# Second block of a two-block model: 20 of the 22 gate and up tiles of each layer as seven half products (Strassen's scheme in Winograd's form)

### What does this kernel compute?

```python
def hybrid_layer(h, ...):
    ...
    h = layer_norm(ALPHA * h + mix, ln1_g, ln1_b)

    a = jnp.einsum('bld,df->blf', h, w1)
    b = jnp.einsum('bld,df->blf', h, w3)
    y = jnp.einsum('blf,fd->bld', jax.nn.silu(a) * b, w2)
    return layer_norm(ALPHA * h + y, ln2_g, ln2_b)

def second_block(x, meta, ...):
    h = jnp.concatenate([jnp.broadcast_to(meta[None].astype(x.dtype), (Bsz, N_META, D_MODEL)), x], axis=1)
    h = layer_norm(h, ln_emb_g, ln_emb_b)
    ...
    for l in range(DEPTH_2):          # 2 layers, D_MODEL 1024, D_FF 2816
        h = hybrid_layer(h, ...)
    return h[:, N_META:]
```

### What does the change do?

A tile's 1024 x 256 weights are cut into four blocks: upper or lower 512 rows, gate or up columns. The stream is cut likewise: upper or lower 512 channels, first or second half of the tokens (264 or 256 each). The eight products of a block and a half stream become seven, each of 4 chunks and three terms, 84 matmuls of 264 (or 256) columns a tile, each product in a PSUM bank of its own. The four weight sums of a tile are made by GpSimd (three into the ring slot that follows the unit's, one in place), the four stream sums once a layer by VectorE from a stream that GpSimd puts together, and the high and low parts of all sums by ScalarE and VectorE. Seven additions of VectorE a tile put the products together. The first two tiles of a layer stay as they were; the second of them no longer runs side by side with the first. A tile now takes two slots of the ring. The residual of the down product is no longer put together by VectorE, as GpSimd has done it.

```diff
+        PLAIN = 2
+        SEVEN = [HALF_F - PLAIN, HALF_F]
...
+        PRODUCT_BANK = [[vbank[q], vbank[q + 1], abank[0], abank[1], abank[2], abank[3], vbank[2 - q]] for q in FIRST_V]
...
+            plain = PLAIN if g == 0 else 0
+            UNITS += [[("w_ffn1_2", P * i, P, 0), ("w_ffn3_2", P * i, P, 0)] for i in range(plain)]
+            USED += [(VL, "fu0", i) for i in range(plain)]
+            SEVEN_U.append(len(UNITS))
+            for s in range(SEVEN[g]):
+                i = HALF_F * g + plain + s
+                UNITS += [[("w_ffn1_2", P * i, P, 0), ("w_ffn3_2", P * i, P, 0)], []]
+                USED += [(None, 7 * seven_before(0, g, s) + 4, 0), (None, 7 * seven_before(0, g, s) + 7, 0)]
             DOWN_U.append(len(UNITS))
...
+                def weight_steps(g, s):
+
+                    n, k = SEVEN_U[g] + 2 * s, KC // 2
+                    raw_w, made = unit_view(l, n, False, wring), pair_view(l, n, False, wring)
+                    w11, w12, w21, w22 = raw_w[:, 0:k, 0:P], raw_w[:, k:KC, 0:P], raw_w[:, 0:k, P:2 * P], raw_w[:, k:KC, P:2 * P]
+                    pool.wait_ge(loaded2[unit_slot(l, n)], 16 * unit_loads(l, n))
+                    l_, n_ = unit_before(l, n + 1)
+                    plan, stage, i = USED[n_]
+                    if plan is None:
+                        pool.wait_ge(pair_filled, 7 * seven_before(l_, 0) + stage)
+                    else:
+                        pool.wait_ge(v_filled, plan.layer(l_).count(stage, i))
+                    link(pool.tensor_tensor(made[:, 0], w21, w22, ALU.add))
+                    pool.tensor_tensor(w21, w11, w21, ALU.subtract).then_inc(weight_sums, 1)
+                    link(pool.tensor_tensor(made[:, 1], made[:, 0], w11, ALU.subtract))
+                    pool.tensor_tensor(made[:, 2], w12, made[:, 1], ALU.subtract).then_inc(weight_sums, 1)
+
+                weight_steps(0, 0)
+                wide = S if l == LAYERS - 1 else L2
+                for c in range(KC):
+                    pool.wait_ge(h_low, KC * norm_index(l, 0) + c + 1)
+                    pool.tensor_tensor(X[:, c, 0:wide], h_lo[:, c, 0:wide], h_hi[:, c, 0:wide], ALU.add).then_inc(part_set, 1)
+                for g in range(2):
+                    for s in range(1 - g, SEVEN[g]):
+                        weight_steps(g, s)
...
+                def pair_gate(g, s):
+
+                    n = SEVEN_U[g] + 2 * s
+                    act.wait_ge(loaded2[unit_slot(l, n)], 16 * unit_loads(l, n))
+                    act.activation(unit_view(l, n, True)[:, :, 0:P].bitcast(FR), unit_view(l, n, False, wring)[:, :, 0:P], ACT.Copy)
+
+                def pair_up(g, s):
+
+                    n = SEVEN_U[g] + 2 * s
+                    act.wait_ge(weight_sums, 2 * seven_before(l, g, s) + 1)
+                    act.activation(unit_view(l, n, True)[:, :, P:2 * P].bitcast(FR), unit_view(l, n, False, wring)[:, :, P:2 * P], ACT.Copy).then_inc(w_high, 1)
+
+                def pair_made(g, s):
+
+                    n = SEVEN_U[g] + 2 * s
+                    act.wait_ge(weight_sums, 2 * seven_before(l, g, s) + 2)
+                    act.activation(pair_view(l, n, True).bitcast(FR), pair_view(l, n, False, wring), ACT.Copy).then_inc(w_high, 1)
+
+                norm(ALl, 0, norm_index(l, 0), colsL[:, LN1B:LN1B + KC], h_hi, last, lambda: pair_gate(0, 0))
+                pair_up(0, 0)
+                pair_made(0, 0)
+                wide, hw = (S, S // 2) if last else (L2, HW)
+                for i in (3, 2, 1, 0):
+                    act.wait_ge(part_sum, step_count(l, 4))
+                    act.activation(steps_hi[:, i, :, 0:hw].bitcast(FR), steps_f[:, i, :, 0:hw], ACT.Copy).then_inc(gate_step, 1)
 
                 def hidden_high(g, n):
-                    act.wait_ge(v_freed, VLl.count(f"fu{g}", n))
+                    if g == 0 and n < PLAIN:
+                        act.wait_ge(v_freed, VLl.count("fu0", n))
+                    else:
+                        act.wait_ge(part_sum, part_count(l, g, n - (PLAIN if g == 0 else 0), 8))
                     act.activation(hid_hi[:, n, 0:S if last else L2].bitcast(FR), hidden[:, n, 0:S if last else L2], ACT.Copy).then_inc(hid_high, 1)
 
+                def gate_half(g, s, k):
+
+                    n = (PLAIN if g == 0 else 0) + s
+                    act.wait_ge(part_sum, part_count(l, g, s, 6 * k + 1))
+                    x = hidden[:, n, hw * k:hw * k + hw]
+                    act.activation(x, x, ACT.Silu).then_inc(gate_step, 1)
+
+                def first_product(g, s):
+
+                    u = seven_before(l, g, s)
+                    act.wait_ge(pair_filled, 7 * u + 1)
+                    if s >= 1 or g == 1:
+                        act.wait_ge(part_sum, part_count(l, g, s, 2 - 8))
+                    act.activation(part1[:, 0:hw], vbank[FIRST_V[l]][:, 0:hw], ACT.Copy).then_inc(gate_step, 1)
+
                 for g in range(2):
-                    for n in range(HALF_F):
-                        weights_high(l, FFN_U[g] + n + 3)
-                        act.activation(cols(hidden[:, n, :], last), bank(take(f"fg{g}", n), last), ACT.Silu).then_inc(a_freed, 1)
-                        if n >= 1:
+                    if g == 0:
+                        for n in range(PLAIN):
+                            act.activation(cols(hidden[:, n, :], last), bank(take("fg0", n), last), ACT.Silu).then_inc(a_freed, 1)
+                        for n in range(PLAIN):
+                            hidden_high(0, n)
+                    first_n = PLAIN if g == 0 else 0
+                    for s in range(SEVEN[g]):
+                        n, more = first_n + s, s + 1 < SEVEN[g]
+                        if s >= 1:
+                            gate_half(g, s - 1, 1)
+                        first_product(g, s)
+                        if more:
+                            pair_gate(g, s + 1)
+                        if s >= 1:
                             hidden_high(g, n - 1)
+                        gate_half(g, s, 0)
+                        if more:
+                            pair_up(g, s + 1)
+                            pair_made(g, s + 1)
+                        else:
+                            weights_high(l, DOWN_U[g])
+                            weights_high(l, DOWN_U[g] + 1)
...
+                def pair_low(g, s, kind):
+
+                    n, u = SEVEN_U[g] + 2 * s, seven_before(l, g, s)
+                    if kind == "made":
+                        dve.wait_ge(w_high, LU * l + n + 2)
+                        dve.tensor_tensor(pair_view(l, n, False).bitcast(FR), pair_view(l, n, False, wring), pair_view(l, n, True), ALU.subtract).then_inc(w_low, 1)
+                        return
+                    which = slice(0, P) if kind == "gate" else slice(P, 2 * P)
+                    dve.wait_ge(w_high, LU * l + n + 1)
+                    dve.wait_ge(weight_sums, 2 * u + 2)
+                    cut = dve.tensor_tensor(unit_view(l, n, False)[:, :, which].bitcast(FR), unit_view(l, n, False, wring)[:, :, which], unit_view(l, n, True)[:, :, which], ALU.subtract)
+                    if kind == "gate":
+                        cut.then_inc(w_low, 1)
+
+                def both_low(g, s):
+
+                    pair_low(g, s, "up")
+                    pair_low(g, s, "gate")
+
+                both_low(0, 0)
+                pair_low(0, 0, "made")
+                wide, hw = (S, S // 2) if last else (L2, HW)
+                dve.wait_ge(part_set, SETS * (l + 1))
+                x11, x21, x12, x22 = (X[:, 4 * k:4 * k + 4, hw * t:hw * t + hw] for t in range(2) for k in range(2))
+                made = [steps_f[:, i, :, 0:hw] for i in range(4)]
+                dve.tensor_tensor(made[0], x12, x11, ALU.subtract).then_inc(part_sum, 1)
+                dve.tensor_tensor(made[2], x22, x12, ALU.subtract).then_inc(part_sum, 1)
+                dve.wait_ge(part_sum, step_count(l, 1))
+                dve.tensor_tensor(made[1], x22, made[0], ALU.subtract).then_inc(part_sum, 1)
+                dve.wait_ge(part_sum, step_count(l, 3))
+                dve.tensor_tensor(made[3], x21, made[1], ALU.subtract).then_inc(part_sum, 1)
+
+                def steps_low(j):
+
+                    i = 3 - j
+                    dve.wait_ge(gate_step, step_high_count(l, j + 1))
+                    dve.tensor_tensor(steps_lo[:, i, :, 0:hw].bitcast(FR), made[i], steps_hi[:, i, :, 0:hw], ALU.subtract).then_inc(part_sum, 1)
+
+                steps_low(0)
+                steps_low(1)
...
+                def part(g, s, k):
+
+                    u = seven_before(l, g, s)
+                    n = (PLAIN if g == 0 else 0) + s
+                    low_half, high_half = hidden[:, n, 0:hw], hidden[:, n, hw:wide]
+                    p2, p4, p7, p6, p5, p3 = (b[:, 0:hw] for b in PRODUCT_BANK[l][1:])
+                    p1, u2, u3 = part1[:, 0:hw], part2[:, 0:hw], part3[:, 0:hw]
```

(153 more changed lines are left out.)

85 lines of the change are left out of this document (53 added, 32 removed).

### Where does the old version spend its time?

The page is one execution under the profiler, slowest core; times in us unless marked ns, Lnnn a source line. Parts: engine busy times, 40 slices in busy tenths (PEclk is TensorE's granted clock), DMA queues, the critical chain, the costliest instruction groups (busy, mean ns, idle before and its releaser), DMA issues. The chain is left out here.

```text
span 2714.9 us, 36902 instructions
## 1 busy us (share of the span) xinstructions
PE 2617.6 (96%) x15845; PEld 1874.8 (69%) x15845; DVE 940.7 (35%) x1509; ACT 660.4 (24%) x1133; POOL 240.7 (9%) x249
## 2 busy tenths in 40 slices
PE   7999899999999999999899999999999999999998
PEld 4756664444444444444398879999999887788887
DVE  5656631111112111112242545333224344533334
ACT  3326530000010000010222344222223234422221
POOL 2425110000000000000000800000000070000000
PEclk9989999999999999999899999999999999999999
DMA  7381059999999999999811204223232220423322
GB/s 284 107 304 49 1 195 403 429 428 428 428 428 428 428 429 428 428 428 428 286 36 60 71 1 133 84 80 109 79 86 64 63 71 1 124 84 97 108 74 74
DMA packets 241349, 561.10 MB, mean 207 GB/s; under 512 B 29801, under 2 KB 194035, under 8 KB 216140
## 3 DMA queue, kind: packets, MB, share of 16 engines
q1 hardware_dynamic: 236240, 548.48, 52.6%
q0 software_dynamic: 2080, 8.37, 0.9%
q10 hardware_dynamic: 2908, 2.47, 0.3%
HBM read 555.07 MB, written 4.23 MB: 206 GB/s over the span
## 5 line engine op out<-in xcount | busy, mean ns | idle before, releaser
L2306 PE MATMUL vpsum<-ring,arena 128*64 128x512 f32 x2048 | 443.4, 593 | 0.0
L2306 PEld LDWEIGHTS vpsum<-ring,arena 128*64 128x64 f32 x2048 | 145.5, 137 | 287.8 <-issue 287.6
L2488 PE MATMUL apsum<-stream_r,wring_r 128*128 128x264 f32 (+1 forms) x2208 | 331.9, 309 | 0.0
L2488 PEld LDWEIGHTS apsum<-stream_r,wring_r 128*128 128x128 f32 x2208 | 303.4, 189 | 24.7 <-issue 3.4
L1638 DVE TENSOR_TENSOR wring_r<-wring,wring_r 128x2048 fp32r<-128x2048 f32 (+3 forms) x100 | 207.0, 2074 | 322.7 <-ACT wring_r L1056 322.7
L1056 ACT ACTIVATE wring_r<-wring 128x2048 fp32r<-128x2048 f32 (+3 forms) x100 | 172.9, 1729 | 490.0 <-DMA wring<-w_ffn 455.9
L2488 PE MATMUL vpsum<-stream_r,wring_r 128*128 128x264 f32 (+1 forms) x1728 | 271.4, 315 | 1.6 <-DVE body L1797 1.6
L2488 PE MATMUL vpsum<-work_r,wring_r 128*128 128x264 f32 (+1 forms) x1758 | 272.7, 316 | 0.0
L2339 PE MATMUL vpsum<-ring,arena 128*64 128x512 f32 x1024 | 244.0, 632 | 22.9 <-DMA ring<-w_down 22.2
L2488 PEld LDWEIGHTS vpsum<-work_r,wring_r 128*128 128x128 f32 x1758 | 247.2, 188 | 23.4 <-issue 1.7
L2488 PEld LDWEIGHTS vpsum<-stream_r,wring_r 128*128 128x128 f32 x1728 | 243.3, 188 | 23.6 <-DVE body L1797 2.0
(11 more groups left out here) (471 smaller groups left out, 3144.4 us busy)
## 6 DMA issues: line engine op xcount, KB each, us to landing
ring<-w_gate SPq DMA_DIRECT2D x64, 2048.0 KB, 20.1
ring<-w_up SPq DMA_DIRECT2D x64, 2048.0 KB, 14.4
ring<-w_down SPq DMA_DIRECT2D x64, 2048.0 KB, 17.7
wring<-w_ffn SPq DMA_DIRECT2D x88, 512.0 KB, 4.7
ring<-w_ada SPq DMA_DIRECT2D x12, 2048.0 KB, 15.1
wring<-w_ffn SPq DMA_DIRECT2D x32, 704.0 KB, 4.3
ring<-w_in SPq DMA_DIRECT2D x5, 2048.0 KB, 18.8
wring<-w_in SPq DMA_DIRECT2D x8, 1024.0 KB, 5.3
```

Of the source, the lines that this page charges most:

```text
L2306: last = pe.matmul(banks[g][CAP * blk:CAP * blk + CAP, :], xin[:, 2 * r + c, :], w[:, at:at + 512], start=r + c == 0, stop=r + c == 4)
L2488: last = pe.matmul(dst, w_[:, c, col:col + P], x_.bitcast(FR), start=c == opened and i == 0, stop=c == chunks - 1 and i == 2)
```

### How fast was the old version?

| what | value |
|---|---|
| time, median of 3 runs | 2721.81 us (2717.08 to 2723.89) |
| profiled execution, span | 2714.9 us |
| TensorE busy | 2617.6 us (96%) |
| VectorE busy | 940.7 us (35%) |
| ScalarE busy | 660.4 us (24%) |
| GpSimd busy | 240.7 us (9%) |

### What happened to the run time?

New time over old: 1.0068, so slower.

The changed kernel takes 2735.5 us (median of 5 runs, 2730.08 to 2741.74) against 2717.08 us (5 runs) for the kernel before: ratio 1.0068, 95% interval 1.0046 to 1.0089. It is slower by about 18 us and lies above the forecast range. The profiled execution has a span of 2731.6 us, 16.7 us more than that of before.

A forecast was written before the change was run, and what follows sets the result against it. TensorE was taken to bound the gate and up stages: 54 us off its path, less 22 (12 for the weights' chain, 10 for stage starts and down-product waits), gives 32 us less, 2690 us, range 2662 to 2722.

The forecast's parts named there:

- The step that failed: Gate and up stages: what the change adds lies mostly beside TensorE; 22 us charged against 54 us taken off the path.
- The work removed: Gate and up tiles: 84 matmuls of 96 remain, saving 1.45 us a tile (first layer) and 1.23 (last), together 54 us.
- The chain of the weights: Tiles: slot release, load, four GpSimd sums, low parts; 20.4 us for two tiles, costing 0.3 us a tile, 12 over 40.
- The stage's start: Start of each layer's stage: TensorE waits for plain tiles to be drained and stream sums made, about 3 us a layer.
- The wait after the down product: Before each layer's second tile group: TensorE waits until the down product is drained, about 2 us.
- The way to the other side: Tiles: weight sums of 2.88 us make the chain 26.1 us for two tiles, kernel about 2800 us; slower given 0.15.

### Why was the prediction wrong?

The main cause of the slower time is that GpSimd's new sums and VectorE's operations on SBUF hold each other up. A GpSimd sum of 128x512 takes 1.29 us alone and up to 2.9 us behind a VectorE operation with two SBUF inputs; a VectorE operation that starts during a sum ends only after it, one of 528 columns about 0.55 us after it. With three of VectorE's second inputs moved from SBUF to PSUM and all sums at full length the kernel took 2703.99 us, against 2746.64 us with the same instructions and these inputs in SBUF.

The Trainium skill, "SBUF — State Buffer", section "SBUF: two separate sides", describes an exclusive lock on a shared port, taken for a whole instruction by a GpSimd operation, or by a VectorE operation that has two SBUF inputs or runs in a mode with two ports. The traces agree: the 280 additions with one PSUM input kept their 0.41 to 0.43 us beside the sums.

The step that failed: the forecast took what the change adds to lie mostly beside TensorE's path. It priced GpSimd's sums and VectorE's operations each as if the other engine stood still, and gave the stream sums, which GpSimd puts together once a layer during the norm, no cost to VectorE's norm. Against the forecast the stage starts cost 23.0 us more, the tiles 22.0 us more beyond TensorE's own work, that work 2.2 us more, the wait after the down product 2.1 us less, and unchanged stretches 3.6 us more: together the 48.7 us between 32 us less and the measured 16.7 us more.

- **The work removed: right.** Forecast were 10.19 and 9.86 us of TensorE's work a tile. Where nothing holds TensorE up the half products take 10.21 and 9.92 us a tile, 121.6 and 118.1 ns a matmul. Over 40 tiles that is 51.8 us less than before (454.5 less 402.7 us), where 54 were forecast.
- **The chain of the weights: the right mechanism, terms mis-sized.** The forecast put load, four sums and low parts after the release of the ring's slot, with four products 20.4 us for two tiles, and took 0.3 us of loss a tile. Measured at the medians: release to first sum 5.8 us (5.7 forecast), sums 7.0 us (6.3), low parts and handoff 3.2 us (2.6), and with the four products 22.1 and 21.9 us for two tiles. It was taken for an even race with TensorE's work, so each tenth of a microsecond above it counts: the tile groups save 17.8 us, 34.0 less than the removed work, where 12 were allowed. Of the 34.0 us 4.7 are matmuls at half clock in two tiles. With most of each weight sum left out the tiles take TensorE's 10.2 and 9.9 us and the kernel 2704.7 us.
- **The stage's start: the term that failed most.** Forecast were 3 us a layer for draining the plain tiles and making the stream sums. Measured were 14.7 and 14.3 us more than before for the whole start. The forecast treated GpSimd's stream sums as work beside the path, but VectorE's norm is the path there: its scale operation rose from 0.76 to 1.86 us and two of its five-column operations from 0.17 to 1.19 and 1.12 us. With the stream sums cut to one column the start was 9.4 and 8.1 us shorter and the kernel took 2717.59 us.
- **The clock, a consequence.** In the first layer TensorE stands idle for 4.5 us before the first half product, the granted clock is 0.83 in the mean of the 20 us around it (part of it at the half level, 1.2 GHz), and the first 24 matmuls follow each other every 220 ns instead of 121, 2.4 us lost. The forecast had no such term.
- **The wait after the down product:** forecast 2 us a layer, measured 0.96 and 0.94 us.
- **The way to the other side was half right.** It was named as sums on GpSimd of 2.88 us each. One of the four sums does take 2.7 to 2.9 us in 27 of 40 tiles, and so the chain lengthens by 1.5 to 1.7 us for two tiles and not by the 5.7 that were put there. The cost of the two stage starts, 29 us, was not in it.

The trace of the kernel before already had such meetings, ahead of the stages that change. VectorE's low part of 528 columns (two SBUF inputs, 0.70 us elsewhere) takes 1.23 us beside a sum of GpSimd, and the sums of 528 columns, whose mean of 1.48 us gave the forecast its price, take from 1.29 to 1.80 us:

```profile
1536.29 1.23 DVE L1740 TENSOR_TENSOR work_r<-body,work_r 128x528 fp32r<-128x528 f32 x1 [1.62 <-ACT work_r L1126]
```

```profile
L844 POOL TENSOR_TENSOR body<-stream_r x12: 1294/1328/1803, 1535.6 to 2226.7; 128x528 f32<-128x528 f32 x12
```

With both kinds of sum cut down the kernel took 2684.35 us, 35.6 us less than the kernel before, beside a forecast of 32 us less. The costs that were left out or mis-sized are thus those of GpSimd's sums. For the tiles it is shown that the meetings and not the sums' own length make the loss; for the stage's start it is read from the lengths in the trace and from the run with short stream sums, and no run kept those sums whole and took the meetings away. What stays open is the rest of the stage's start, 4.5 and 5.1 us a layer with both kinds of sum cut down, which the trace puts down to the drained plain tiles and half clock but which no run took away.

### What carries over to other kernels?

Before work is moved to an idle GpSimd, list the operations of VectorE that will run beside it, above all those with two SBUF inputs, and charge each meeting to both: the one that starts second waits for the other, so even an operation on five columns can cost 1.2 us. The trace of the kernel before can show such meetings: look for operations of one form whose lengths differ. It hurts most where VectorE is the path (a norm's statistics and its chunks) and where a chain through a ring of buffers is about as long as the work it feeds. A second input in PSUM, if there is one to choose, avoids the meeting.

### What did the runs show of the hardware?

- A 128x512 sum on GpSimd took 1.26 to 1.31 us alone and up to 2.90 us when an operation of VectorE with two SBUF inputs held it up. The delay goes by when the two meet and not by how much the second one does: five columns took 1.19 us instead of 0.17.
- GpSimd's memset of 128x1536, which reads nothing, took 1.38 us in all 40 tiles of the run with short weight sums, and 16 multiplications of VectorE with two SBUF inputs that started during one kept 0.69 to 0.71 us.
- In the run with the one-column stream sums, a sum of one column on GpSimd took 0.59 us while VectorE's norm ran and 0.19 us when it did not.
- 84 matmuls of 264 or 256 columns follow each other every 121.6 and 118.1 ns; the 512-column matmuls of the last layer before took 231 ns, so halving the columns there costs 2% of TensorE's time.
- In the 20 us in which TensorE stood idle for 4.5 us the granted clock was 0.83 in the mean, and matmuls right after the idle stretch came at about half pace, every 220 ns instead of 121.
